# Expert weights in three places instead of two, with another order of the work on each block

### Which function is being tuned?

```python
# _moe: 64 experts, top 8 of each token, FF = 256
hid = jax.nn.silu(xb @ w_gate[e]) * (xb @ w_up[e])
routed = acc.at[tok].add((hid @ w_down[e]) * w[:, None])
shared = (jax.nn.silu(h @ ws_gate) * (h @ ws_up)) @ ws_down
y = shared + routed
# _layer
x = x + gt2 * y
return _rmsnorm(x, g_final)
```

### What was edited?

- Three places for the split weights instead of two (`mhi`, `mlo`, each 9 pieces of 8 KB per partition). A piece may be loaded again when the expert three before has finished with it. The room comes from `x1` and `gt2`, which lie where a place now is: the shared expert's result is scaled by `gt2` and added to `x1` in the routing section, `x1` is stored to DRAM (2 MB), and both are loaded back in the last section. ACT waits for that store before its first split of block 1.
- Look-ups: PE reads one number per block (`T_SLOT`) ahead of the row transposes, ACT reads two and DVE one at the top of their turn. Counts of finished splits go by block instead of by expert: a block without a new expert adds one too.
- PE's order in a turn: rows transposed, first half of gate/up, hidden rows transposed, second half of gate/up, down.
- ACT and DVE: the first weight piece is split before the row evictions, the second after the hidden ones, and the down piece in the turn of its own block instead of one turn later. ACT evicts both halves of the result.

```diff
+        x1_dram = dram("x1_dram", [SEQ, D])
+        x1f, x1_out = sem("x1_shared"), sem("x1_out")
...
-        blktab = at("blktab", [1, 6, P], 4, I32)
-        T_EXPERT, T_NEW, T_COUNT, T_FILLS, T_BEFORE, T_PLACE = range(6)
+        blktab = at("blktab", [1, 5, P], 4, I32)
+        T_EXPERT, T_NEW, T_FILLS, T_BEFORE, T_SLOT = range(5)
+        NPL = 3
...
-        mhi = at("mhi", [P, 6, 2048], 104, R)
-        mlo = at("mlo", [P, 6, 2048], 152, R)
-        wraw = at("wraw", [P, 6, 2048], 152)
+        mhi = at("mhi", [P, 3 * NPL, 2048], 52, R)
+        mlo = at("mlo", [P, 3 * NPL, 2048], 124, R)
+        wraw = at("wraw", [P, 3 * NPL, 2048], 124)
...
-            new = look(sp, T_NEW, b, 2)
-            for place in range(2):
+            new = look(sp, T_NEW, b, NPL)
+            for place in range(NPL):
                 with sp.If(new == place + 1):
-                    e, n, before = (look(sp, row, b, most) for row, most in ((T_EXPERT, NE - 1), (T_COUNT, NE), (T_BEFORE, NBLK)))
-                    s = 3 * place + pc
-                    with sp.If(n > 2):
+                    e, before = look(sp, T_EXPERT, b, NE - 1), look(sp, T_BEFORE, b, NBLK)
+                    with sp.If(before > 0):
 
                         sp.wait_ge((gu0_done, gu_done, dn_done)[pc], before)
                         sp.sem_inc(place_free, 1)
+                    s = 3 * place + pc
...
+                sp.wait_ge(x1f, 2 * TT)
+                sp.dma_start(x1_dram.rearrange("(t p) d -> p t d", p=P), x1[:, :, :]).then_inc(x1_out, 16)
...
+                dve.tensor_scalar(col(T_BEFORE), late8[:, NPL - 1:NPL], 1.0, 0.0, ALU.subtract, ALU.max)
...
+                dve.tensor_scalar(col(T_SLOT), half[:, 2:3], 3.0, 3.0, ALU.mult, ALU.subtract).then_inc(blk_done, 1)
...
-                    dve.tensor_copy(shacc[:, t, 512 * h:512 * h + 512], PS[:, tile["bank"], :]).then_inc(emptied["D"], 1)
+                    half_cols = slice(512 * h, 512 * h + 512)
+                    dve.tensor_tensor(shacc[:, t, half_cols], PS[:, tile["bank"], :], gt2[:, half_cols], ALU.mult).then_inc(emptied["D"], 1)
+                    dve.wait_ge(emptied["D"], tile["nth"])
+                    dve.tensor_tensor(x1[:, t, half_cols], x1[:, t, half_cols], shacc[:, t, half_cols], ALU.add).then_inc(x1f, 1)
...
-                def hi(i, u, back, k, pc):
-
-                    b, par, there = block_of(i, u, back, k)
-                    if not there:
-                        return
-                    new = look(act, T_NEW, b, 2)
-                    for place in range(2):
+                def hi(b, new, fills, pc):
+
+                    for place in range(NPL):
                         with act.If(new == place + 1):
                             s = 3 * place + pc
-                            act.wait_ge(wland[s], look(act, T_FILLS, b, NE) * (32 if pc < 2 else 16))
+                            act.wait_ge(wland[s], fills * (32 if pc < 2 else 16))
                             act.activation(mhi[:, s, :], wraw[:, s], ACT.Copy).then_inc(mhi_done[pc], 1)
+                    with act.If(new == 0):
+                        act.wait_ge(mhi_done[pc], b)
+                        act.sem_inc(mhi_done[pc], 1)
...
-                        act.activation(ysb[:, par, 0:512], PS[:, 4 + 2 * par, :], ACT.Copy).then_inc(y_a, 1)
+                        act.activation(ysb[:, par, 0:512], PS[:, 4 + 2 * par, :], ACT.Copy)
+                        act.activation(ysb[:, par, 512:], PS[:, 5 + 2 * par, :], ACT.Copy).then_inc(y_a, 1)
 
                 def body(i, u, k):
+                    b, par, there = block_of(i, u, 0, k)
+                    if there:
+                        new, fills = look(act, T_NEW, b, NPL), look(act, T_FILLS, b, NE)
+                        if isinstance(b, int) and b == 1:
+                            act.wait_ge(x1_out, 16)
+                        hi(b, new, fills, 0)
                     rows_hi(i, u, k)
                     hidden_hi(i, u, k)
+                    if there:
+                        hi(b, new, fills, 1)
                     result(i, u, k)
-                    hi(i, u, 0, k, 0)
-                    hi(i, u, 0, k, 1)
                     silu(i, u, k)
-                    hi(i, u, 1, k, 2)
+                    if there:
+                        hi(b, new, fills, 2)
                 steps(act, body, 3)
...
-                def lo(i, u, back, k, pc):
-
-                    b, par, there = block_of(i, u, back, k)
-                    if not there:
-                        return
-                    new = look(dve, T_NEW, b, 2)
-                    for place in range(2):
+                def lo(b, new, pc):
+
+                    for place in range(NPL):
                         with dve.If(new == place + 1):
                             s = 3 * place + pc
-                            dve.wait_ge(mhi_done[pc], look(dve, T_COUNT, b, NE))
+                            dve.wait_ge(mhi_done[pc], b + 1)
                             dve.tensor_tensor(mlo[:, s, :], wraw[:, s, :], mhi[:, s, :].bitcast(F), ALU.subtract).then_inc(mlo_done[pc], 1)
+                    with dve.If(new == 0):
+                        dve.wait_ge(mlo_done[pc], b)
+                        dve.sem_inc(mlo_done[pc], 1)
...
-                def result(i, u, k):
-                    b, par, there = block_of(i, u, 3, k)
+                def body(i, u, k):
+                    b, par, there = block_of(i, u, 0, k)
                     if there:
-                        dve.wait_ge(dn_done, b + 1)
-                        if some(b - 1):
-                            dve.wait_ge(y_out[par], sent(i, u, 3))
-                        dve.tensor_copy(ysb[:, par, 512:], PS[:, 5 + 2 * par, :]).then_inc(y_d, 1)
-
-                def body(i, u, k):
+                        new = look(dve, T_NEW, b, NPL)
+                        lo(b, new, 0)
                     rows_lo(i, u, k)
                     hidden_lo(i, u, k)
-                    result(i, u, k)
-                    lo(i, u, 0, k, 0)
-                    lo(i, u, 0, k, 1)
+                    if there:
+                        lo(b, new, 1)
                     hidden(i, u, k)
-                    lo(i, u, 1, k, 2)
+                    if there:
+                        lo(b, new, 2)
                 steps(dve, body, 3)
...
-                def gate_up(i, u, k):
+                def gate_up(i, u, k, slot, pc):
                     b, par, there = block_of(i, u, 1, k)
                     if there:
-                        count, place = look(pe, T_COUNT, b, NE), look(pe, T_PLACE, b, 1)
-                        pe.wait_ge(xT_lod, b * 2 + 2)
-                        for pc in range(2):
-                            pe.wait_ge(mlo_done[pc], count)
-                            s = DS(place * 3 + pc, 1)
-                            for c in range(4):
-                                mm = mm3(pe, PS[:, par, :], xT_hi[:, par, 4 * pc + c], xT_lo[:, par, 4 * pc + c],
-                                         mhi_gu[:, s, :, c, :], mlo_gu[:, s, :, c, :], pc == 0 and c == 0, pc == 1 and c == 3)
-                            mm.then_inc(gu_done if pc else gu0_done, 1)
-
-                def down(i, u, k):
+                        if pc == 0:
+                            pe.wait_ge(xT_lod, b * 2 + 2)
+                        pe.wait_ge(mlo_done[pc], b + 1)
+                        s = DS(slot + pc, 1)
+                        for c in range(4):
+                            mm = mm3(pe, PS[:, par, :], xT_hi[:, par, 4 * pc + c], xT_lo[:, par, 4 * pc + c],
+                                     mhi_gu[:, s, :, c, :], mlo_gu[:, s, :, c, :], pc == 0 and c == 0, pc == 1 and c == 3)
+                        mm.then_inc(gu_done if pc else gu0_done, 1)
+
+                def down(i, u, k, slot):
                     b, par, there = block_of(i, u, 2, k)
                     if there:
-                        count, place = look(pe, T_COUNT, b, NE), look(pe, T_PLACE, b, 1)
-                        pe.wait_ge(hT_lod, b + 1)
-                        pe.wait_ge(mlo_done[2], count)
+                        pe.wait_ge(mlo_done[2], b + 1)
                         if some(b - 1):
                             pe.wait_ge(y_a, b - 1)
-                            pe.wait_ge(y_d, b - 1)
-                        s = DS(place * 3 + 2, 1)
+                        pe.wait_ge(hT_lod, b + 1)
+                        s = DS(slot + 2, 1)
                         for c in range(2):
                             for n in range(2):
                                 w = slice((2 * c + n) * 512, (2 * c + n + 1) * 512)
...
                                          c == 0, c == 1)
...
+                def slot_of(i, u, back, k):
+                    b, par, there = block_of(i, u, back, k)
+                    return look(pe, T_SLOT, b, 3 * NPL - 3) if there else None
+
+                last_slot = [None]
+
                 def body(i, u, k):
+
```

(51 more changed lines are left out.)

### What did one profiled run look like?

How to read it: one execution, slowest core, us unless ns; L and a number is a source line. 1 busy time by engine, 2 the same in 40 slices (tenths; PEclk the granted TensorE clock), 3 DMA queues, 4 the chain that set the end, 5 groups by cost and what they waited for, 6 DMA issues and landing times. The chain is left out here.

```text
span 1916.4 us, 31851 instructions
## 1 busy us (share of the span) xinstructions
PE 1644.7 (86%) x7656; PEld 1316.0 (69%) x7657; DVE 1052.4 (55%) x1287; ACT 789.4 (41%) x1008; POOL 354.4 (18%) x316
## 2 busy tenths in 40 slices
PE   3898999977889889999768799989988988899844
PEld 1787888844657768888557677777777766777631
DVE  2527852223654342243356666775766777667738
ACT  3315641234533222222121355665655666455600
POOL 1000000000000000000010234543444454434420
PEclk9898999977899989999889899998999999999977
DMA  8221112204232312323321567886777788767737
GB/s 332 83 66 29 35 53 66 88 28 154 80 98 96 110 45 90 108 88 109 143 73 59 169 210 249 296 294 229 254 279 261 269 293 294 258 237 236 246 129 286
DMA packets 118118, 312.56 MB, mean 163 GB/s; under 512 B 39542, under 2 KB 41854, under 8 KB 109344
## 3 DMA queue, kind: packets, MB, share of 16 engines
q1 hardware_dynamic: 97824, 276.28, 42.3%
q0 software_dynamic: 20224, 35.37, 5.3%
HBM read 309.47 MB, written 40.81 MB: 183 GB/s over the span
## 5 line engine op out<-in xcount | busy, mean ns | idle before, releaser
L1741 DVE TENSOR_TENSOR mlo<-wraw,mhi 128x2048 fp32r<-128x2048 f32 x156 | 356.0, 2291 | 154.7 <-ACT mhi L1684 153.7
L1684 ACT ACTIVATE mhi<-wraw 128x2048 fp32r<-128x2048 f32 x156 | 297.0, 1917 | 140.9 <-DMA wraw<-in_w_exp_up_dram 67.0
L226 DVE TENSOR_TENSOR wlo<-raw,whi 128x2048 fp32r<-128x2048 f32 x51 | 116.6, 2291 | 308.7 <-ACT whi L218 308.7
L231 PE MATMUL PS<-mhi,xT_hi 128*128 x544 | 232.2, 427 | 52.3 <-issue 29.6
L218 ACT ACTIVATE whi<-raw 128x2048 fp32r<-128x2048 f32 x51 | 97.5, 1913 | 369.6 <-PE PS L233 367.2
L233 PE MATMUL PS<-mlo,xT_hi 128*128 x544 | 224.6, 413 | 0.0
L232 PE MATMUL PS<-mhi,xT_lo 128*128 x544 | 223.7, 411 | 0.0
L1661 POOL DMA_INDIRECT y_dram<-ysb,slotcur x68 | 115.9, 1705 | 385.0 <-DVE ysb L1771 380.4
L231 PE MATMUL PS<-hT_hi,whi 128*128 128x512 f32 x416 | 164.6, 396 | 14.0 <-PEq L1024 6.1
L231 PEld LDWEIGHTS PS<-mhi,xT_hi 128*128 128x128 f32 x544 | 110.4, 203 | 82.0 <-issue 60.1
L232 PE MATMUL PS<-hT_hi,wlo 128*128 128x512 f32 x416 | 163.8, 394 | 0.0
(11 more groups left out here) (354 smaller groups left out, 2955.9 us busy)
## 6 DMA issues: line engine op xcount, KB each, us to landing
wraw<-in_w_exp_gate_dram SPq DMA_DIRECT2D x104, 512.0 KB, 4.4
wraw<-in_w_exp_up_dram SPq DMA_DIRECT2D x104, 512.0 KB, 5.5
wraw<-in_w_exp_down_dram SPq DMA_DIRECT2D x52, 1024.0 KB, 5.4
raw<-in_w_in_dram SPq DMA_DIRECT2D x36, 1024.0 KB, 5.0
wmr<-in_w_mod_dram SPq DMA_DIRECT2D x32, 512.0 KB, 4.2
yb<-y_dram SPq DMA_DIRECT2D x8, 2048.0 KB, 10.2
wm<-in_w_mod_dram SPq DMA_DIRECT2D x8, 1024.0 KB, 14.8
raw<-in_w_branch_gla_dram SPq DMA_DIRECT2D x4, 1024.0 KB, 4.9
```

The source lines that it names most:

```text
L226: dve.tensor_tensor(wlo[:, i % NSPLIT], raw[:, i % NRAW], whi[:, i % NSPLIT].bitcast(F), ALU.subtract)\
L231: pe.matmul(o, ahi, bhi, start=start, stop=False)
L1684: act.activation(mhi[:, s, :], wraw[:, s], ACT.Copy).then_inc(mhi_done[pc], 1)
L1741: dve.tensor_tensor(mlo[:, s, :], wraw[:, s, :], mhi[:, s, :].bitcast(F), ALU.subtract).then_inc(mlo_done[pc], 1)
```

### What were the times without the change?

| | |
|---|---|
| time, median of 3 runs | 1921.11 us (1917.93 to 1924.97) |
| the profiled execution | 1918.38 us, span 1916.4 us |
| PE busy | 1644.7 us (86%) |
| PEld busy | 1316.0 us (69%) |
| DVE busy | 1052.4 us (55%) |
| ACT busy | 789.4 us (41%) |
| POOL busy | 354.4 us (18%) |
| granted PE clock, mean | 0.93 |
| DMA | 312.56 MB, mean 163 GB/s |
| last section: loads of `yb` | 8 of 2048 KB, 10.2 us from issue to landing |

### What happened to the run time?

Faster: a run takes 3.0% less time than it did.

The changed kernel takes 1863.07 us (median of 4 runs, 1859.67 to 1867.11) against 1921.32 us of the kernel before beside it: a ratio of 0.9697, 95% interval 0.9668 to 0.9726. It is faster by 3.0%.

The account below looks back on a forecast made before the run. The prediction took PE to set the loop's pace, held up by waits for late weight pieces and hidden rows. 1921 - 80 (loop) + 12 (start and end) = 1853 us, range 1805 to 1900.

Parts of the forecast that it names:

- gate/up pieces that land late: In the block loop, ACT stands 62.7 us before its splits for them; Silu and the hidden rows stand behind those splits.
- the third place brings the pieces a turn earlier: In the block loop, gate/up pieces are there one turn earlier; no size of its own was given.
- Half a gate/up ahead of the hidden transposes: In PE's turn, it covers the chain through Silu and DVE; no size of its own was given.
- Look-ups on PE: In PE's turn, 24.3 us of "issue" behind PE's waits move to where matmuls already queued hide them.
- Down pieces: On ACT, loaded a turn ahead but split a turn earlier, so part of its 38.8 us of waits stays.
- A block: In the loop over 68 blocks, 10.1 us each instead of 11.3 us, about 80 us less in all.
- The store of x1: At the loop's start, the first blocks wait for this store, adding about 8 us.
- The end: The last section loads 2.5 MB more, up to 8 us, partly hidden, about 4 us net.
- The rival, the down piece holding ACT in every turn: In the loop, the earlier split holds ACT, blocks stay at 11.4 us, 1940 us; chance of slower 0.08.

### Why was the prediction right, and where its reasons were wrong?

The main cause of the measured outcome is a look-up less for each weight piece on SP, the engine that only issues the loads. Its register, branch and DMA-issuing instructions, which the profile doesn't count as busy, filled 667 of 733 us of the loop in the kernel before and set when each piece was asked for. With that look-up alone removed from the kernel before, ACT's waits for weights fell from 112 to 47 us and the time fell to 1877.75 us against 1916.24, two thirds of the change's 3.0%. Most of the rest is the third place: with the whole change, except that the down piece was split a turn later, the kernel took 1862.09 us, and 1877.17 us when besides that no piece was loaded further ahead than in the kernel before. These two, 38 and 15 us, make up the 54 us between 1916.24 and 1862.09; what else the change did, its costs at the start and the end included, adds nothing to them in sum.

With the whole change and SP slowed to 739 us of instructions of its own, the kernel took 1940.13 us against 1918.57: nothing else in the change makes up for an SP that slow. It was 72 us slower than in the kernel before, so what three places give at SP's old time is not shown. They cost SP time too: with as many look-ups its own time was 613 us with three places and 572 us with two.

The time (1853 us forecast, 1863.07 measured), the direction and the range were right, the time partly by luck. Step by step:

- The prediction said that ACT stands before its splits for gate/up pieces that land late, that Silu and the hidden rows stand behind them, and that the third place brings the pieces a turn earlier. The symptom was read rightly, and these waits are gone after. Late pieces were put down to the number of places alone, but in the kernel before SP waited for a place only 66 of 733 us. **This is the step that failed**: the time that SP needs to ask for a piece has no term in the sum, and it carried 38 us; loading further ahead, with the faster SP, gave 15.
- Half a gate/up ahead of the hidden transposes was to cover the chain through Silu and DVE. It has no effect of its own that can be measured: with PE's old order put back in the kernel after, the time was 1860.03 us.
- Look-ups on PE were to move to where queued matmuls hide them. The 24.3 us of "issue" did go. But in the kernel before with only SP's look-up removed, PE still stood 31.0 us for issue there, and the loop was 36.6 us shorter all the same. What the change did to orders and look-ups on PE, ACT and DVE may be read as the 10 us between that run's loop (721.2 us) and the loop of the kernel after without loading further ahead (710.9 us), each from one profile and with SP's own time 572 and 604 us; no run tested these look-ups alone.
- Down pieces were to keep their slack, so that part of ACT's wait for them stays. 37.1 us stay, as forecast. They cost nothing that can be measured: with that split a turn later the time was 1862.09 us.
- A block was to take 10.1 us, about 80 us less in all; it took 10.2 us. The saving was 64 us, mostly because the 11.3 us that it started from, read between 1200 and 1800 us, is above the mean of the whole loop, 11.1 us. The sum came near through a cause that it did not contain.
- The store of x1 was to cost about 8 us at the start. The loop did begin 8.1 us later in the profiled run, but that match is chance: seven other runs with the same start began between 1081.2 and 1089.0 us against 1081.3 before, and ACT never stood for the store, as its split for block 1 follows the one ahead of it without a gap. The end was to cost 4 us more and cost 5.1; the seven other runs with that end had 4.5 to 5.8 us.
- The rival, the down piece holding ACT in every turn, did not come in the kernel after. Where SP was slowed to 739 us, ACT stood 119.7 us for down pieces.

On the issuing of loads the Trainium skill, DMA: Bandwidth & Descriptors, section "Issuing engines are not separate DMA queues", says that the sequencer's time to start a DMA is usually small beside the DMA. The trace agrees for the instruction that starts it: in the kernel before it took 0.34 to 0.38 us, against 4.4 to 5.5 us from issue to landing (medians). What SP did around it was not small: 4.0 us from piece to piece, because where each piece lies is looked up at run time.

### What carries over to other kernels?

Look at the engine that issues the DMAs as at any other: if its issues come at an even distance and it shows few waits, look in the trace for register and branch instructions, which no busy column counts; what looked like late DMA on the other engines was here, for the most part, late asking. Read what is needed at run time once, and test on a value that is already there, until another engine sets the pace. More room to load ahead was worth 15 us here with the faster issuer, and its own test costs the issuer time.

### What did the runs show of the hardware that was not expected?

A few more instructions in SP's loop can cost more than what they do. With one look-up more in each of the three branches of a piece SP's code was fetched again at every pass: 185 instruction packets instead of 31, and 4.9 us instead of 0.27 us at the loop's top, 144 us in all, beside about 96 us for the look-ups themselves (an estimate, 148 of 0.65 us). With one look-up ahead of the branches a second fetch of 2.3 us a pass came to it. So the kernel after was only a few look-ups short of that, and nothing in its profile shows it: its 31 packets are like the 30 of the kernel before. The Trainium skill, Runtime: NRT & Kernel Launch, section "Instruction fetch mechanics", says that a taken branch to code outside the two blocks that the sequencer holds forces a fetch by DMA before it goes on; the extra packets and the time at the loop's top agree.
